# A layer's attention out-projection begun inside the stage before it

**Trace summary.** The page is one execution under the profiler, slowest core; times in us unless marked ns, Lnnn a source line. Parts: engine busy times, 40 slices in busy tenths (PEclk is TensorE's granted clock), DMA queues, the critical chain, the costliest instruction groups (busy, mean ns, idle before and its releaser), DMA issues. The chain is left out here.

```text
span 3690.7 us, 52488 instructions
## 1 busy us (share of the span) xinstructions
PE 3514.7 (95%) x22324; PEld 2801.6 (76%) x22324; DVE 1819.5 (49%) x2565; ACT 1181.4 (32%) x1641; POOL 648.5 (18%) x444
## 2 busy tenths in 40 slices
PE   7999998998999999999899899999899999989999
PEld 6888774586888788887558678887678887768887
DVE  5766635745445566554474443335543335363332
ACT  3222333524212322223262332233442223253223
POOL 4202112131202120211113121220011211001112
PEclk9999999999999999999999999999999999999999
DMA  5565421002443355442000223322032322113231
GB/s 189 174 211 160 135 72 35 7 4 92 130 150 119 116 160 184 154 153 81 30 12 4 88 85 97 99 88 85 24 103 92 100 95 86 55 59 101 92 103 57
DMA packets 445212, 358.01 MB, mean 97 GB/s; under 512 B 15990, under 2 KB 441012, under 8 KB 444980
## 3 DMA queue, kind: packets, MB, share of 16 engines
q1 hardware_dynamic: 444980, 354.67, 30.4%
HBM read 350.43 MB, written 2.10 MB: 96 GB/s over the span
## 5 line engine op out<-in xcount | busy, mean ns | idle before, releaser
L570 DVE TENSOR_TENSOR ring_wlo<-ring_raw,ring_whi 128x2048 fp32r<-128x2048 f32 (+4 forms) x270 | 575.3, 2131 | 377.9 <-ACT ring_whi L551 346.8
L551 ACT ACTIVATE ring_whi<-ring_raw 128x2048 fp32r<-128x2048 f32 (+3 forms) x278 | 490.2, 1764 | 639.7 <-PE f_ps L1028 248.1
L1026 PE MATMUL f_ps<-act_hi,ring_whi 128*128 128x512 f32 x1280 | 502.5, 393 | 3.3 <-DVEq L1180 3.3
L1028 PE MATMUL f_ps<-act_hi,ring_wlo 128*128 128x512 f32 x1280 | 498.6, 390 | 0.0
L1027 PE MATMUL f_ps<-act_lo,ring_whi 128*128 128x512 f32 x1280 | 498.1, 389 | 0.0
L1136 POOL TENSOR_TENSOR f_glo<-f_v,f_ghi 128x512 fp32r<-128x512 f32 x88 | 237.5, 2699 | 1056.7 <-ACT f_ghi L1128 1056.7
L1026 PEld LDWEIGHTS f_ps<-act_hi,ring_whi 128*128 128x128 f32 x1280 | 240.4, 188 | 53.9 <-DVEq L1180 5.0
L1028 PEld LDWEIGHTS f_ps<-act_hi,ring_wlo 128*128 128x128 f32 x1280 | 240.3, 188 | 50.9
L1118 ACT ACTIVATE f_t<-f_ps 128x512 f32<-128x512 f32 x88 | 52.6, 598 | 703.4 <-PE f_ps L1028 656.4
L1027 PEld LDWEIGHTS f_ps<-act_lo,ring_whi 128*128 128x128 f32 x1280 | 240.5, 188 | 49.0
L1026 PE MATMUL f_ps<-f_ghi,ring_whi 128*128 128x512 f32 x704 | 277.4, 394 | 0.0
(11 more groups left out here) (559 smaller groups left out, 6063.4 us busy)
## 6 DMA issues: line engine op xcount, KB each, us to landing
ring_raw<-in_w_ff_in SPq DMA_DIRECT2D x176, 512.0 KB, 4.7
f_ada_raw<-in_w_ada SPq DMA_DIRECT2D x128, 512.0 KB, 5.5
ring_raw<-in_w_mlp SPq DMA_DIRECT2D x64, 1024.0 KB, 5.2
ring_raw<-in_w_in SPq DMA_DIRECT2D x42, 1024.0 KB, 4.9
ring_raw<-in_w_ff_out SPq DMA_DIRECT2D x32, 768.0 KB, 4.6
ring_raw<-in_w_ff_out SPq DMA_DIRECT2D x32, 640.0 KB, 4.0
ring_raw<-in_w_out SPq DMA_DIRECT2D x16, 1024.0 KB, 5.2
ada_raw<-in_w_ada SPq DMA_DIRECT2D x16, 512.0 KB, 7.6
```

What stands on the lines that cost most here:

```text
L551: eng.activation(self.w_hi[:, i % self.SPLIT, 0:s.nk, 0:w], self.raw[:, i % self.RAW, 0:s.nk, 0:w], ACT.Copy)\
L570: eng.tensor_tensor(self.w_lo[:, i % self.SPLIT, 0:s.nk, 0:w], self.raw[:, i % self.RAW, 0:s.nk, 0:w], self.w_hi[:, i % self.SPLIT, 0:s.nk ...
L1026: eng.matmul(out, wh, o_hi[:, a, :], start=(s.first and q == 0), stop=False)
L1028: return eng.matmul(out, wl, o_hi[:, a, :], start=False, stop=(s.last and q == s.nk - 1))
```

**Old kernel.**

| | us |
|---|---|
| median of 3 runs | 3691.78 |
| lowest to highest | 3690.8 to 3700.75 |
| profiled execution | 3692.47 |
| span in its trace | 3690.7 |
| TensorE busy | 3514.7 (95%) |
| VectorE busy | 1819.5 (49%) |
| ScalarE busy | 1181.4 (32%) |
| GpSimd busy | 648.5 (18%) |

**Computes.**

```python
o_a = rwkv7_mixer(z_a, ...)   # 256 features
o_b = mla_mixer(z_b, ...)     # 512 features
o_c = retention_mixer(z_c, ...)  # 256 features
mixed = jnp.concatenate([o_a, o_b, o_c], axis=-1) @ w_out[l]
x = x + g2[:, None, :] * mixed
h = modulate(rms_norm(x), sh3, sc3)
x = x + 0.5 * g3[:, None, :] * swiglu(h, w_ff2_in[l], w_ff2_out[l])

# the end of rwkv7_mixer: y comes from a scan over states
y = (head_norm(y, RWKV_LN_EPS) * ln_g + ln_b).astype(z.dtype)
bonus = jnp.sum(rh * kh * r_k, axis=-1, keepdims=True) * vh
return (y + bonus).reshape(B, S, RWKV_WIDTH) * g
```

**Patch.** The six MLA and retention tiles are rounded by ScalarE and their residuals taken by GpSimd at the start of the states stage, and TensorE computes the products of the first two weight slots with these six tiles between the steps (slot 0) and around and after the end of the steps (slot 1), in PSUM banks that stay open into the next stage. The products with tiles 0 and 1 end the states stage. The first two weight slots are loaded during the chunk stage; the third is split in the states stage. The bonus's elementwise products go from the states to GpSimd's part of the chunk stage; the states use fewer PSUM banks (one `ps` and one `pb`, which `pn` shares), and the residuals of the weights stand at other places between VectorE's steps. The projection then runs slots 2 and 3 with three pairs of banks. Addresses of the new tiles and changed argument lists are left out below.

```diff
-def products(nc, k, ph, name, slots, operands, more, need, epilogue, norm, side=None, vectors=None, sums=False, late=0):
+def products(nc, k, ph, name, slots, operands, more, need, epilogue, norm, side=None, vectors=None, sums=False, late=0, begun=None):
...
+    done = len(begun) if begun else 0
+    split_from = base if cold else base + AHEAD + (done > 0)
...
-        ps = [[ctx.enter_context(nc.psum_tensor(f"{name}_ps{a}{b}", [P, 512], F32)) for b in (0, 1)] for a in (0, 1)]
-        act_epi, vec_epi, pool_epi, buffers, room, *hooks = epilogue(ctx, own, wait_group, banks_free, lambda g: ps[g % 2])
+        ps = (begun or []) + [[ctx.enter_context(nc.psum_tensor(f"{name}_ps{a}{b}", [P, 512], F32)) for b in (0, 1)]
+                              for a in range(done, 3 if done else 2)]
+        turns = len(ps)
...
-                for t in range(DT):
+                for t in range(0 if done else DT):
                     norm.round_hi(eng, t)
...
-            g = lead
+            g = lead or done
             for i, s in enumerate(slots):
-                if i < lead:
+                if i < max(lead, done):
...
-                if s.first and g >= 2:
-                    eng.wait_ge(banks_free, g - 1)
+                if s.first and g >= turns:
+                    eng.wait_ge(banks_free, g - turns + 1)
...
-            rwkv_chunks(nc, k, ph, l, feat, vt, Wm, Qm, yl)
-            rwkv_states(nc, k, ph, l, z_rw, feat, carry, Wm, Qm, yl, gate, slots_out, gate)
-        add_projected(nc, k, ph, f"out1{l}", slots_out, o, mod(5), (k.ring.hi, k.ring.lo))
-
-
-def add_projected(nc, k, ph, name, slots, o, gate_col, pair, sums=True):
+            rwkv_chunks(nc, k, ph, l, z_rw, feat, vt, Wm, Qm, yl)
+            begun = [[ctx.enter_context(nc.psum_tensor(f"out1{l}_ps{a}{b}", [P, 512], F32)) for b in (0, 1)] for a in (0, 1)]
...
+            hi = [t[:, i, :] for t, n in ((first, 2), (rest, 5), (last, 1)) for i in range(n)]
+            lo = [lo[:, t, :] for t in range(DT)]
+            tmp = ups[0][:, :].rearrange("p (q v) -> p q v", q=4)
+            rwkv_states(nc, k, ph, l, z_rw, feat, carry, Wm, Qm, yl, slots_out, o, tmp, hi, lo, begun)
+            room = Wm[:, :, :, :].rearrange("p q c v -> p (q c v)").rearrange("p (t s) -> p t s", s=S)
+            add_projected(nc, k, ph, f"out1{l}", slots_out, None, mod(5), (Apart(hi), Apart(lo)), room=room, begun=begun)
...
+        @block.sync
+        def _(eng):
+            made(eng, "YQ", 1, 1)
+            for i in range(k.ring.next, k.ring.next + Ring.RAW):
+                k.ring.load(eng, i)
...
+                if b == 0:
+                    r_k = k.vec1[:, AT_1["rwkv_r_k"]:AT_1["rwkv_r_k"] + 2]
+                    for t in (0, 1):
+                        eng.tensor_scalar(z[:, t, 1:S + 1], z[:, t, 1:S + 1], r_k[:, t:t + 1], None, ALU.mult)\
+                           .then_inc(rk_scaled, 1)
+                    for t in (0, 1):
+                        eng.wait_ge(rk_scaled, t + 1)
+                        eng.tensor_tensor(z[:, t, 1:S + 1], z[:, t, 1:S + 1], z[:, 2 + t, 1:S + 1], ALU.mult).then_inc(rk_done, 1)
...
-def rwkv_states(nc, k, ph, l, z, feat, carry, Wm, Qm, yl, gate, slots_out, o):
+class Apart:
+
+    def __init__(self, tiles):
+        self.tiles = tiles
+
+    def __getitem__(self, at):
+        return self.tiles[at[1]]
+
+
+def rwkv_states(nc, k, ph, l, z, feat, carry, Wm, Qm, yl, slots_out, o, tmp, hi, lo, out):
...
+    gate = o[:, 0:2, :]
     with ExitStack() as ctx:
-        tmp = ctx.enter_context(nc.sbuf_tensor(f"rws{l}_tmp", [P, 4, 64], F32))
         st = feat["K"][:, :, :].rearrange("p q (c v) -> p q c v", c=NCH)
         sq, rk = feat["B"][:, 0:2, :], feat["B"][:, 2:4, :]
         rstd, extra = feat["A"][:, 0:2, :], feat["A"][:, 2:4, :]
-        ps = [ctx.enter_context(nc.psum_tensor(f"rws{l}_ps{i}", [P, 512], F32)) for i in range(2)]
+        ps = ctx.enter_context(nc.psum_tensor(f"rws{l}_ps", [P, 512], F32))
         py = [ctx.enter_context(nc.psum_tensor(f"rws{l}_py{i}", [P, 512], F32)) for i in range(2)]
-        pb = [ctx.enter_context(nc.psum_tensor(f"rws{l}_pb{i}", [P, 512], F32)) for i in range(2)]
-        pn = [ctx.enter_context(nc.psum_tensor(f"rws{l}_pn{i}", [P, 512], F32)) for i in range(2)]
+        pb = ctx.enter_context(nc.psum_tensor(f"rws{l}_pb", [P, 512], F32))
+        pn = (pb, ps)
         block = ctx.enter_context(nc.Block())
 
         def cols(name):
...
 
         @block.sync
         def _(eng):
-            for i in range(base, min(base + Ring.AHEAD + Ring.RAW, ring.run_end[base])):
+            for i in range(base + Ring.RAW, min(base + Ring.AHEAD + Ring.RAW, ring.run_end[base])):
                 ring.load(eng, i)
 
         @block.gpsimd
         def _(eng):
             ph.clear(eng)
-            r_k = cols("rwkv_r_k")
-            for t in (0, 1):
-                eng.tensor_scalar(rk[:, t, :], z[:, t, 1:S + 1], r_k[:, t:t + 1], None, ALU.mult).then_inc(rk_scaled, 1)
-            for t in (0, 1):
-                eng.wait_ge(rk_scaled, t + 1)
-                eng.tensor_tensor(rk[:, t, :], rk[:, t, :], z[:, 2 + t, 1:S + 1], ALU.mult).then_inc(rk_done, 1)
+            for a in range(2, DT):
+                eng.wait_ge(hi_ready, a - 1)
+                eng.tensor_tensor(lo[a], o[:, a, :], hi[a].bitcast(F32), ALU.subtract).then_inc(lo_made, 1)
 
         @block.scalar
         def _(eng):
-            for i in range(base, base + Ring.AHEAD):
-                ring.round_hi(eng, i)
+            def round_hi(a):
+                eng.activation(hi[a], o[:, a, :], ACT.Copy).then_inc(hi_ready, 1)
+
+            round_hi(2)
+            ring.round_hi(eng, base)
+            for a in range(3, DT):
+                round_hi(a)
+            ring.round_hi(eng, base + 1)
+            ring.round_hi(eng, base + 2)
             eng.preload_act_table_set("natural_log_exp_and_others")
             for t in (0, 1):
                 eng.wait_ge(y_made, t + 1)
...
                 eng.activation(rstd[:, t, :], pn[t][:, :], ACT.Ln, scale=1.0 / HD, bias=k.eps[:, 1:2]).then_inc(logged, 1)
                 eng.wait_ge(logged, t + 1)
                 eng.activation(rstd[:, t, :], rstd[:, t, :], ACT.Exp, scale=-0.5).then_inc(inv_ready, 1)
+            for t in (0, 1):
+                eng.wait_ge(gated, t + 1)
+                round_hi(t)
 
         @block.vector
         def _(eng):
-            parts = [(i, q) for i in range(base, base + Ring.AHEAD) for q in range(0, KC, 2)]
+            ln_g, ln_b = cols("rwkv_ln_g"), cols("rwkv_ln_b")
+
+            def add_bonus(t):
+                eng.wait_ge(rk_summed, t + 1)
+                eng.tensor_tensor(extra[:, t, :], pb[:, :], z[:, 4 + t, 1:S + 1], ALU.mult).then_inc(bonus, 1)
+
+            def add_bias(t):
+                eng.wait_ge(bonus, t + 1)
+                eng.scalar_tensor_tensor(out=extra[:, t, :], in0=extra[:, t, :], scalar=ln_b[:, t:t + 1], in1=gate[:, t, :],
+                                         op0=ALU.add, op1=ALU.mult).then_inc(biased, 1)
+
+            def take_los(i, first):
+                for q in (first, first + 2):
+                    ring.take_lo_part(eng, i, q)
 
             for i in range(NCH - 1):
                 if i > 0:
...
                     if i == 0:
                         eng.tensor_copy(tmp[:, both, :], Qm[:, both, c, :]).then_inc(q_added, 1)
                     else:
-                        pc = ps[i % 2][:, 128 * d:128 * d + 128].rearrange("p (t v) -> p t v", t=2)
+                        pc = ps[:, 128 * d:128 * d + 128].rearrange("p (t v) -> p t v", t=2)
                         eng.tensor_tensor(tmp[:, both, :], pc, Qm[:, both, c, :], ALU.add).then_inc(q_added, 1)
                 eng.wait_ge(q_added, 2 * i + 2)
                 for d in (0, 1):
...
                     e = carry[:, both, c].unsqueeze(2).to_broadcast([P, 2, 64])
                     eng.tensor_tensor(st[:, both, n, :], tmp[:, both, :], e, ALU.mult).then_inc(s_ready, 1)
                 eng.wait_ge(s_ready, 2 * i + 2)
-                for _ in range((0, 0, 0, 1, 2, 2, 3)[i]):
-                    ring.take_lo_part(eng, *parts.pop(0))
-            ln_g, ln_b = cols("rwkv_ln_g"), cols("rwkv_ln_b")
-            for t in (0, 1):
-                eng.wait_ge(rk_summed, t + 1)
-                eng.tensor_tensor(extra[:, t, :], pb[t][:, :], z[:, 4 + t, 1:S + 1], ALU.mult).then_inc(bonus, 1)
-            for t in (0, 1):
-                eng.wait_ge(bonus, t + 1)
-                eng.scalar_tensor_tensor(out=extra[:, t, :], in0=extra[:, t, :], scalar=ln_b[:, t:t + 1], in1=gate[:, t, :],
-                                         op0=ALU.add, op1=ALU.mult).then_inc(biased, 1)
+                if i == 1:
+                    add_bonus(0)
+                elif 2 <= i < 6:
+                    take_los(base + i // 4, (0, 4)[i % 2])
+                elif i == 6:
+                    add_bonus(1)
+                    add_bias(0)
+            add_bias(1)
             for t in (0, 1):
```

(114 more changed lines are left out.)

1 line of the change is left out of this document (removed).

**Estimate beforehand.** TensorE was taken to bound the whole kernel (95% busy), so only its idle or slow stretches could give time. Its work and waits summed to 37.6 us per layer, taken as 12 us saved, 24 in all: 3668 us, range 3661 to 3678.

**Effect.** About level: a run takes 0.44% less time than it did.

| | before | after |
|---|---|---|
| median of 9 runs, us | 3690.8 | 3675.43 |
| lowest to highest, us | 3688.48 to 3700.75 | 3672.66 to 3684.5 |
| span of the trace, us | 3690.7 | 3676.5 |
| ratio after/before, with 95% interval | | 0.9956 [0.9947, 0.9964] |

The account below looks back on a forecast made before the run.

Parts of the forecast that it names:

- The steps stretch by about 3 us, and not all that goes between them hides: States: 6 to 8 products a step (1.3 to 1.8 us) exceed the wait they fill; last output about 3 us later.
- 2.5 were forecast: TensorE's remaining waits from the states' start to the third slot, put at about 2.5 us a layer.
- Sum of 37.6 us a layer from the stage's start to the third slot, 12 us saved: TensorE from 833.7: third slot begins at 871.3, before at 882.2 or somewhat later; 12 us a layer taken.
- The weights arrive in the chunk stage while nobody wants them: no cost: Chunk stage: weights for the out-projection arrive there while nobody wants them, at no cost.
- GpSimd's residuals cost only if they are late for their products: States: six residuals at 2083 ns end about 847, just in time; at 2884 near 852, costing 3 to 4 us a layer.
- The bonus products fit GpSimd's wait: Chunk stage: bonus products moved to GpSimd fit its 12.26 us wait before 768.13, at no cost.
- The strongest way to the other side, late residuals that hold back every step: States: late residuals stop in-order TensorE each step, chunk stage lengthens, 12 us given back: 3692 us; slower at all 0.02.
- two terms put at nothing: Weights loaded in the chunk stage, and GpSimd's early-tile residuals in the states if in time: both forecast without cost.

**Why the prediction was right in direction and a third of the forecast gain was missing.**

The main cause of the 15.4 us is that TensorE's waits in the states and before the out-projection are filled with 72 products a layer that were ready. From the start of the states to the third weight slot of the out-projection TensorE waited 10.3 us in layer 0 before and 2.6 us after. With the 36 products of the first slot put behind the steps the kernel was 13.7 us slower than the changed one, 10.2 us of it in the two layers; with all 72 put at the end the time was 1.0042 of the kernel before. So no gain is left without this overlap; the shorter splitting of tiles and the earlier weights don't make up for the change's own costs.

A part of the gain comes by way of TensorE's clock. In the kernel before, layer 0, the pair of products for the sums of squares took 3.78 us and the first eight products of the out-projection 3.46 us, at half the clock; with TensorE kept busy these places ran at full clock, where the like takes about 2.0 and 1.8 us. Against that the first products of the states took 3.48 us in place of 1.95. By these rows the clock gives some 2 of the 8.9 us by which the third slot begins earlier in layer 0, an estimate, as no run set the clock alone.

- *The steps stretch by about 3 us, and not all that goes between them hides.* Right in kind, too small in size. The last outputs begin 8.2 and 9.6 us later than before, and still 5.8 us later in both layers with the two disturbances told of below taken away. Without the first slot's products between them they began 3.7 and 5.6 us sooner, and the third slot began 6.0 and 4.2 us later, for 36 products of 8.2 us. The time to the third slot held all the same, as TensorE works on through the longer chain: without the disturbances it waited 2.0 us there, 2.5 were forecast.
- *Sum of 37.6 us a layer from the stage's start to the third slot, 12 us saved.* The 37.6 was well sized: with the two disturbances taken away (residuals on VectorE, constants in place of the loaded weights) it took 38.0 us in both layers. The saving wasn't: the sum itself gives 10.9 (882.2 less 871.3), 12 was taken, and the kernel without the disturbances saved 11.1 a layer up to the last update of x. That this kernel measured 24.9 us less than the one before it (3670.4 beside 3695.27), where 24 were forecast, is thus in part luck: its two layers account for 22.2. In the changed kernel it took 40.3 and 41.7 us; up to the last update of x the layers saved 8.8 and 7.5 us, not 12.
- *The weights arrive in the chunk stage while nobody wants them: no cost.* This step failed. With the load in it the chunk stage took 104.8 to 107.0 us (eight stages), without it 102.2 to 104.2 us (six, the two of the kernel before among them): 2.7 us a layer by the means. Of these, 1.7 are one gap of TensorE's 27 to 31 us before the stage's end, which all eight have and none of the six; the rest wasn't traced to a place. Nobody wants the weights, but TensorE wants instructions, and their packets go through the same DMA engines: with the load they lie 6.2 to 7.9 us apart there, without it at most 5.0, and in all eight stages the gap ends 2.2 to 2.4 us behind the begin of the late packet. Behind it, in six of the eight layers with the load, the states' first products ran at the slow clock (3.48 us and 3.75 us in the changed kernel, where 1.95 us is usual), in none of the six without. That the gap brings the slow clock with it is what this count suggests; no run set the clock alone.
- *GpSimd's residuals cost only if they are late for their products.* This step failed too, though the residuals were fast (1282 ns, not 2083) and never late. What they cost lay on another engine: VectorE's state products stood for 1.12 and 1.34 us in layer 0, 0.54 and 1.34 in layer 1, in place of 0.29, while they ran. With the residuals on VectorE no state product took over 293 ns, and the third slot began 2.4 and 2.9 us sooner, with a better clock as part of both. The kernel before could have told: two of its state products took 0.69 and 0.95 us beside GpSimd's bonus products, and the 2083 ns used for the forecast was the middle between 32 residuals of about 1290 ns and 32 of about 2875 that ran beside a VectorE subtraction.
- *The bonus products fit GpSimd's wait.* Right: they took 5.6 us of 12.3, and the block behind them was not late.
- *The strongest way to the other side, late residuals that hold back every step.* It didn't happen; no wait of TensorE for a residual of an early tile is in the trace. The longer chunk stage that went with it did happen, by 1.3 and 4.1 us.

The forecast's error is thus two terms put at nothing, and 12 us taken where 11 were there. By the one trace of each kernel the stretches from the states' start to the last update of x saved 16.2 us of the 24, the chunk stages took 5.4 us more, and the rest of the program came out 3.4 us shorter, which is 14.2 in all. That last part is no effect of the change that any run shows: outside these stages the seven traces differ by up to 6.2 us. VectorE's stall is 1.0 and 1.4 us a layer (39.0 and 39.4 us to the third slot with fast first products and GpSimd's residuals, 38.0 without these). What the changed kernel took beyond that, 1.3 and 2.3 us, goes with the slow clock (granted 0.96 and 0.90 from the start to the third slot, where the kernel without either disturbance had 1.00). With 2.7 us for the chunk stage this is more than the 8.6 us that were missing, so the split in tenths stays open. The measured 3675.43 us lie in the range of 3661 to 3678 partly by luck: the one cost that the prediction sized for a worse outcome, late residuals at 3 to 4 us a layer, didn't come, and others of like size did.

**What to carry to other kernels.**

Work that is ready can be put into the gaps of a serial chain even where each portion is longer than its gap: the chain gets longer, but by less than the work. Before a stage is called free for a transfer, look at what feeds its engines: a stage of many short instructions needs its instruction packets, and a bulk load right there can delay them. Before work is put on an idle GpSimd, ask which VectorE operations with both inputs in SBUF will run beside it and whether they are on the chain. A median over instructions in two different situations is the price of neither: look at the lowest and the highest, and at what ran beside them.

**What the runs showed of the hardware.**

- A VectorE operation with both inputs in SBUF stood beside GpSimd's two-input operation (1.12 and 1.34 us against 0.29), while the one just before it, with an input in PSUM, took its usual time (0.49 us for two) beside the same work. The Trainium skill, page "SBUF — State Buffer", section "Who interferes with whom", says that a VectorE instruction with two SBUF inputs contends with a GpSimd instruction that reads SBUF, over a port pair that is an exclusive lock, and that one with at most one SBUF input, outside the two-port modes, does not contend. By that rule a stall lasts at most until the running GpSimd instruction (1.28 us here) ends, and the trace agrees: 1.34 less 0.29 is 1.05 us, 1.12 less 0.29 is 0.83 us.
- The same holds the other way round. GpSimd's subtraction (128x512, fp32r out) in the MLP of the kernel before took 1287 to 1293 ns in the 32 cases in which VectorE's subtraction of the weights did not run beside it, and 2873 to 2884 ns in the 32 in which it did; in the states, with no such neighbour, it took 1267 to 1337 ns.
- In the eight stages with a load of 2 MB in 1 MB transfers, 6.2 to 7.9 us lie between the starts of two packets of instructions, and TensorE, at work on 64x64 products, stands 1.4 to 2.9 us until 2.2 to 2.4 us behind the start of the late one. In the last 57 us of the six stages without the load the packets come at most 5.0 us apart, and this gap is absent.
- TensorE's granted clock from the start of the states to the third slot was 0.86 and 0.90 in the kernel before, 0.96 and 0.90 in the changed one, and 1.00 in both layers with neither the residuals on GpSimd nor the load. The same four products at the start took 1.95 us at full clock and 3.75 us at half.
